# Norm sums of a transformer block: three matmuls on ones, high and low squares, and the tokens' column from the diagonal

**Profiler page.** One profiled execution on the slowest core, in us unless ns is written; L12 is line 12 of the kernel. 1 busy time (PEld: TensorE's weight loads), 2 busy tenths in 40 slices (PEclk: granted clock), 3 DMA queues, 4 the chain that ended last, 5 costly groups with the idle time before them and its releaser, 6 DMA issues.

```text
span 469.3 us, 6022 instructions; the slowest of 8 cores (468.2 to 469.3 us)
## 1 busy us (share of the span) xinstructions
PE 462.6 (99%) x2368; PEld 385.3 (82%) x2368; DVE 331.9 (71%) x331; ACT 290.3 (62%) x317; POOL 0.2 (0%) x4
## 2 busy tenths in 40 slices
PE   9999999999999999999999999999999999999995
PEld 4887888888888888888888999888888788888884
DVE  4794975660577886765635679798954799998973
ACT  5874765152456547553436878778556888777744
POOL 0000000000000000000000000000000000000000
PEclk9999999999999999999999999999999999999999
DMA  7945031214050150525225999999995769999911
GB/s 221 329 130 179 2 123 58 89 32 148 0 180 25 66 180 0 180 90 180 89 91 170 307 345 334 345 336 328 346 330 209 268 214 323 334 338 345 342 77 45
DMA packets 14668, 90.66 MB, mean 193 GB/s; under 512 B 1712, under 2 KB 2224, under 8 KB 4656
## 3 DMA queue, kind: packets, MB, share of 16 engines
q1 hardware_dynamic: 13632, 88.35, 55.8%
q10 hardware_dynamic: 1008, 1.93, 1.3%
HBM read 89.74 MB, written 0.52 MB: 192 GB/s over the span
## 4 chain that ended last, share of the span: by engine, by line
PE 95%; DVE 2%; issue 1%; ACT 1%; ACTq 0%
PE ps L367 53%; PE ps L354 12%; PE ps L391 9%; PE ps L849 6%; PE ps L398 2%; PE ps L550 2%; PE ps L663 1%; PE ps L599 1%; PE ps L539 1%; PE ps L380 1%; DVE sn L1050 1%; PE ps L525 1%; PE ps L793 1%; PE ps L774 1%; PE ps L526 1%
## 5 line engine op out<-in xcount | busy, mean ns | idle before, releaser
L893 DVE TENSOR_TENSOR W_lo<-raw,W_hi 128x2048 fp32r<-128x2048 f32 x77 | 174.8, 2287 | 48.7 <-ACT W_hi L1387 48.6
L1387 ACT ACTIVATE W_hi<-raw 128x2048 fp32r<-128x2048 f32 x77 | 146.5, 1916 | 41.2 <-PE ps L367 30.6
L367 PE MATMUL ps<-W_hi,X_hi 128*128 128x512 f32 x172 | 68.8, 400 | 0.0
L367 PE MATMUL ps<-W_hi,X_lo 128*128 128x512 f32 x172 | 67.2, 391 | 0.0
L367 PE MATMUL ps<-W_lo,X_hi 128*128 128x512 f32 x172 | 67.0, 389 | 0.0
L367 PEld LDWEIGHTS ps<-W_hi,X_lo 128*128 128x128 f32 x172 | 32.3, 188 | 7.1
L367 PEld LDWEIGHTS ps<-W_lo,X_hi 128*128 128x128 f32 x172 | 32.4, 188 | 6.2
L367 PEld LDWEIGHTS ps<-W_hi,X_hi 128*128 128x128 f32 x172 | 32.3, 188 | 6.3 <-issue 0.2
L367 PE MATMUL ps<-W_hi,x2T_hi 128*128 128x512 f32 x88 | 35.2, 400 | 0.0
L367 PE MATMUL ps<-W_hi,x2T_lo 128*128 128x512 f32 x88 | 34.5, 392 | 0.0
L367 PE MATMUL ps<-W_lo,x2T_hi 128*128 128x512 f32 x88 | 34.3, 390 | 0.0
(11 more groups left out here) (251 smaller groups left out, 878.4 us busy)
## 6 DMA issues: line engine op xcount, KB each, us to landing
raw<-weights SPq DMA_DIRECT2D x78, 1024.0 KB, 11.4
x_raw<-x_t SPq DMA_DIRECT2D x3, 1024.0 KB, 12.4
x_raw<-x_t SPq DMA_DIRECT2D x4, 256.0 KB, 6.1
F_raw<-forget SPq DMA_DIRECT2D x1, 576.0 KB, 13.5
X<-x_own ACTq DMA_DIRECT2D x1, 512.0 KB, 10.2
gfin<-g_final_rows ACTq DMA_DIRECT2D x1, 512.0 KB, 10.0
F_raw<-forget SPq DMA_DIRECT2D x1, 448.0 KB, 16.5
mask<-constants ACTq DMA_DIRECT2D x1, 448.0 KB, 3.6
```

Of the source, the lines that this page charges most:

```text
L367: mm = pe.matmul(bank, a(kx + k), w, start=(first and k == 0 and n == 0), stop=(last and k == 3 and n == 2), skip_group_check=True)
L893: dve.tensor_tensor(W_lo[s][:], raw[RAW_SLOT[u]][:], W_hi[s][:].bitcast(F32), ALU.subtract).then_inc(sem["w_lo"], 1)
L1387: return act.activation(dst, src, func, **kw)
```

**Starting point.**

- median of 3 runs: 471.19 us (471.17 to 471.83)
- profiled execution, its own time: 471.12 us
- its span on the slowest core: 469.3 us (cores 468.2 to 469.3)
- TensorE busy: 462.6 us, 99% of the span
- weight loads of TensorE busy: 385.3 us, 82%
- VectorE busy: 331.9 us, 71%
- ScalarE busy: 290.3 us, 62%
- chain that ended last: TensorE 95%, VectorE 2%, issue 1%, ScalarE 1%
- DMA: 90.66 MB, mean 193 GB/s

**Reference program.**

```python
def rms_norm(x, gain):
    xf = x.astype(jnp.float32)
    y = xf * lax.rsqrt(jnp.mean(xf * xf, axis=-1, keepdims=True) + EPS)
    return (y * gain.astype(jnp.float32)).astype(x.dtype)
...
    h = rms_norm(x, g_mix[l])
    q_a, f_a, i_a, o_a, q_b, k_b, v_b = jnp.split(h @ w_in[l], IN_OFFSETS, axis=-1)
    y_a = hgrn2_mixer(q_a, f_a, i_a, o_a, lb_all[l], g_hgrn[l])
    y_b = stick_breaking_mixer(q_b, k_b, v_b)
    gate_a, gate_b = jnp.split(jax.nn.sigmoid(h @ w_gate[l]), 2, axis=-1)
    merged = gate_a * (y_a @ w_proj_a[l]) + gate_b * (y_b @ w_proj_b[l])
    x = x + merged @ w_out[l]
    x = x + cross_attention(rms_norm(x, g_xattn[l]), rms_norm(mem, g_mem[l]),
                            w_xq[l], w_xkv[l], w_xo[l])
    x = x + swiglu(rms_norm(x, g_ffn[l]), w_ffn_in[l], w_ffn_out[l])
return rms_norm(x, g_final)
```

**Change tried.** The matmuls on ones at the start are three in place of seven. The squares' sum `SQ` is split into `SQ_hi` (ScalarE) and `SQ_lo` (VectorE), and the norm sums are four fp32r matmuls on rounded ones, adding both parts. The eight column matmuls for `rtok` and the two for `rmem` are gone: `own_norm` on VectorE multiplies the finished rows `R` and `Rm` by the identity, tile by tile, and sums along the free axis. `rmem` is thus made after the last memory key is evicted. Tiles 2 and 3 of x are loaded by one DMA each; the order of the loads stays.

```diff
--- before.py
+++ after.py
@@ -116,14 +116,14 @@
 V_ALL = 48
 C_IDENT, C_NEGM, C_MASK = 0, 128, 256
 C_ALL = C_MASK + LEVELS * P
-X_PARTS = [(0, 1), (1, 2), (2, 4), (4, 6), (6, 8)]
-X_PART_OF = (0, 1, 2, 2, 3, 3, 4, 4)
+X_PARTS = [(0, 1), (1, 2), (2, 3), (3, 4), (4, 6), (6, 8)]
+X_PART_OF = (0, 1, 2, 3, 4, 4, 5, 5)
 
 SEMS = """
-vec_in ident_in negm_in mask_in xa0_in xa1_in x0_in x1_in x2_in x3_in x4_in f0_in f1_in f2_in f3_in f4_in f5_in
+vec_in ident_in negm_in mask_in xa0_in xa1_in x0_in x1_in x2_in x3_in x4_in x5_in f0_in f1_in f2_in f3_in f4_in f5_in
 raw0_in raw1_in raw2_in raw3_in raw4_in raw5_in raw6_in raw7_in raw8_in raw9_in raw10_in xown_in gfin_in
 f_hi f_lo w_hi w_lo linear_done half_done quarter_done dve_chain act_chain ones_made qz_made rounded
-lb_diff lb_exp x_first_hi x_first_lo x_hi x_lo x_sq_made x_sq norm0_pe r_ready rtok_ready
+lb_diff lb_exp x_first_hi x_first_lo x_hi x_lo x_sq_made x_sq sq_hi sq_lo norm0_pe r_ready rtok_ready
 f_left f_sig f_clamped lf_ready f_scan ep_exp kd_ready kdT_pe kdT_done i_left S_pe S_left
 q_left gate_left sig_q sig_g qbT_pe qb_ready qaT_pe qT_ready
 v_left d_ready e_ready qk_ready s_done pred_done qe_ready xo_made o_done ms_ready rs_ready ya_ready yaT_pe ya_hi ya_lo
@@ -204,6 +204,9 @@
         yaT_hi, yaT_lo = at("yaT_hi", 184, [P, 4, P], F32R), at("yaT_lo", 186, [P, 4, P], F32R)
         ybT_hi, ybT_lo = at("ybT_hi", 207, [P, 4, P], F32R), at("ybT_lo", 209, [P, 4, P], F32R)
 
+        SQ_hi, SQ_lo = at("SQ_hi", 144, [P, T], F32R), at("SQ_lo", 148, [P, T], F32R)
+        ones_r = at("ones_r", 206, [P, P], F32R)
+        diag, mdiag = at("diag", 194, [P, T]), at("mdiag", 144, [P, M])
         SQ, sq = at("SQ", 202, [P, T]), [at(f"sq{i}", 144 + 4 * i, [P, T]) for i in range(4)]
         gates = at("gates", 198, [P, 2 * D])
         R = at("R", 198, [P, T])
@@ -240,7 +243,7 @@
             return ps[:, b:b + 2, :].rearrange("p a b -> p (a b)")
 
         raw_in = [sem[f"raw{i}_in"] for i in range(11)]
-        x_in = [sem[f"x{i}_in"] for i in range(5)]
+        x_in = [sem[f"x{i}_in"] for i in range(6)]
         f_in = [sem[f"f{i}_in"] for i in range(6)]
 
         def raw_arrived(e, u):
@@ -293,7 +296,8 @@
                 sp_.dma_start(F_raw[:, c0:c1], forget_w[P * c0:P * c1].rearrange("(p c) -> p c", p=P)).then_inc(f_in[i], 16)
 
             for i, (k0, k1) in enumerate(X_PARTS):
-                load_forget(i)
+                if i != 3:
+                    load_forget(i - (i > 3))
                 if i < 2:
 
                     sp_.dma_start(x_raw[:, i, 0:HALF], xT[i, :, 0:HALF]).then_inc(sem[f"xa{i}_in"], 16)
@@ -394,7 +398,7 @@
 
 
             pe.wait_ge(sem["ones_made"], 1)
-            for _ in range(7):
+            for _ in range(3):
                 pe.matmul(ps[:, 7, :], ones[:], ones[:, 0:1].broadcast_to([P, HALF]), start=True, stop=True)
 
 
@@ -413,10 +417,12 @@
                         for h in range(3):
                             forget(h, k, n, slice(half, half + 1) if k < 2 else slice(0, 2))
                 if k == 6:
-                    pe.wait_ge(sem["x_sq"], KT - 1)
-                    pe.wait_ge(sem["ones_made"], 1)
-                    for c in range(2):
-                        mm = pe.matmul(ps[:, 6 + c, :], ones[:], SQ[:, c * HALF:(c + 1) * HALF], start=True, stop=True)
+                    pe.wait_ge(sem["sq_hi"], 1)
+                    pe.wait_ge(sem["sq_lo"], 1)
+                    for n, half in enumerate((SQ_hi, SQ_lo)):
+                        for c in range(2):
+                            mm = pe.matmul(ps[:, 6 + c, :], ones_r[:], half[:, c * HALF:(c + 1) * HALF], start=n == 0, stop=n == 1,
+                                           skip_group_check=True)
                     mm.then_inc(sem["norm0_pe"], 1)
             pe.wait_ge(sem["x_hi"], KT)
             pe.wait_ge(sem["x_lo"], KT)
@@ -431,11 +437,6 @@
             for k in range(KT):
                 for n in range(3):
                     mm = forget(3, k, n)
-                if k == 3:
-                    pe.wait_ge(sem["f_left"], 1)
-                    for t in range(8):
-                        own_sum = pe.matmul(ps[:, 1, t:t + 1], SQ[:, t * P:(t + 1) * P], ones[:, 0:1], start=True, stop=True)
-                    own_sum.then_inc(sem["norm0_pe"], 1)
             tick(mm, "f3")
 
             def turn_keys(h):
@@ -445,7 +446,6 @@
                     pe.wait_ge(sem["kdT_done"], h)
                 else:
                     pe.wait_ge(sem["ident_in"], 16)
-                    pe.wait_ge(sem["rtok_ready"], 1)
                 for c in range(PT_N):
                     mm = pe.transpose(ps[:, c // 4, (c % 4) * P:(c % 4 + 1) * P],
                                       kk[h % 2][:, P + c * P:P + (c + 1) * P], ident[:])
@@ -671,10 +671,7 @@
             def memory_sums():
 
                 pe.wait_ge(sem["m_sq"], 2)
-                pe.matmul(ps[:, 4, 0:M], ones[:], Rm[:], start=True, stop=True)
-                for i in range(2):
-                    mm = pe.matmul(ps[:, 0, i:i + 1], Rm[:, i * P:(i + 1) * P], ones[:, 0:1], start=True, stop=True)
-                mm.then_inc(sem["m_sum_pe"], 1)
+                pe.matmul(ps[:, 4, 0:M], ones[:], Rm[:], start=True, stop=True).then_inc(sem["m_sum_pe"], 1)
 
             def memory_keys(j):
 
@@ -730,7 +727,6 @@
             pe.wait_ge(sem["km_left"], 8)
             pe.wait_ge(sem["gate_left"], 4)
             linear(U_WB, ybT_hi, ybT_lo, 0, 5)
-            pe.wait_ge(sem["rmem_ready"], 1)
             linear(U_WB + 1, ybT_hi, ybT_lo, 0, 0, middle=turn_half(0, "merged", "mT_pe", mg, (("ya_lo", HEADS),)), at=3)
 
             def projection(u, name, hi, lo, b0, middles):
@@ -896,7 +892,8 @@
                 return dve.tensor_tensor(dst, src, hi.bitcast(F32), ALU.subtract)
 
 
-            dve.memset(ones[:], 1.0).then_inc(sem["ones_made"], 1)
+            link(dve.memset(ones[:], 1.0))
+            dve.tensor_copy(ones_r[:], ones[:]).then_inc(sem["ones_made"], 1)
             dve.memset(qb_lo[:].bitcast(F32), 0.0).then_inc(sem["qz_made"], 1)
 
             def forget_lo(i):
@@ -941,6 +938,8 @@
             add_square(6)
             add_square(7)
             forget_lo(5)
+            dve.wait_ge(sem["sq_hi"], 1)
+            lo_of(SQ_lo[:], SQ[:], SQ_hi[:]).then_inc(sem["sq_lo"], 1)
             split_lo(U_V)
 
             l0, l1 = vec[:, V_LB0:V_LB0 + 4], vec[:, V_LB1:V_LB1 + 4]
@@ -1004,6 +1003,15 @@
             decayed_key(1)
             split_lo(U_V + 1)
             split_lo(U_QB)
+
+            def own_norm(to, of, at_, n):
+
+                dve.wait_ge(sem["ident_in"], 16)
+                d = at_[:].rearrange("p (t i) -> p t i", i=P)
+                link(dve.tensor_tensor(d, of[:].rearrange("p (t i) -> p t i", i=P), ident[:].unsqueeze(1).broadcast_to([P, n, P]), ALU.mult))
+                return dve.tensor_reduce(to, d, AX_X, ALU.add)
+
+            own_norm(rtok, R, diag, T // P).then_inc(sem["rtok_ready"], 1)
             gate_and_key(2)
             gate_and_key(3)
             decay(2)
@@ -1216,11 +1224,13 @@
             memory_keys_out(6)
             split_lo(30)
             memory_keys_out(7)
+            own_norm(rmem, Rm, mdiag, M // P).then_inc(sem["rmem_ready"], 1)
 
 
             def merge_a(half):
                 cols = slice(half * HALF, (half + 1) * HALF)
                 dve.wait_ge(sem["linear_done"], unit_done(U_WA + half))
+                dve.wait_ge(sem["rmem_ready"], 1)
                 link(dve.tensor_tensor(mg[:, cols], ps[:, (4, 1)[half], :], gates[:, cols], ALU.mult))
 
             def merge_b(half):
@@ -1454,6 +1464,8 @@
             square(6)
             square(7)
             forget_hi(5)
+            act.wait_ge(sem["x_sq"], KT - 1)
+            f(SQ_hi[:], SQ[:]).then_inc(sem["sq_hi"], 1)
             split_hi(U_V)
             for name, c0, dst, w in (("ident_in", C_IDENT, ident[:], P), ("negm_in", C_NEGM, negm[:], P),
                                      ("mask_in", C_MASK, mask[:].rearrange("p a b -> p (a b)"), LEVELS * P)):
@@ -1497,8 +1509,6 @@
             act.preload_act_table_set(LOG_EXP)
             gate_log(0)
             gate_log(1)
-            act.wait_ge(sem["norm0_pe"], 2)
-            rsqrt_mean(rtok, ps[:, 1, 0:8], D, "rtok_ready")
             decay_exp(0)
             decay_exp(1)
             gate_sigmoid(3)
@@ -1655,7 +1665,6 @@
             split_hi(U_KM + 2)
             act.wait_ge(sem["m_sum_pe"], 1)
             rsqrt_mean(Rm[:], ps[:, 4, 0:M], D, "rm_ready")
-            rsqrt_mean(rmem, ps[:, 0, 0:2], D, "rmem_ready")
             act.wait_ge(sem["yaT_pe"], 1)
             for h in range(HEADS):
                 f(yaT_hi[:, h], ps[:, 6, h * P:(h + 1) * P], scale=vec[:, V_HGRN + h:V_HGRN + h + 1]).then_inc(sem["ya_hi"], 1)
@@ -1729,6 +1738,7 @@
 
             def memory_values(half):
                 act.wait_ge(sem["linear_done"], unit_done(U_VM[2 * half + 1]))
+                act.wait_ge(sem["rmem_ready"], 1)
```

**Estimate beforehand.** The prediction took TensorE as the bound, busy 462.6 of 469.3 us. Its terms, 2.2 - 0.5 + 0.8 + 1.8 + 0.35 - 0.4 = 4.2 us saved, gave 467.0 us, between 465.5 and 469.0.

**Effect.** The edit saved 0.81% of the run time.

| | before | after |
|---|---|---|
| executions | 471.17 to 471.83 us | 466.92 and 467.91 us |
| ratio | 1 | 0.9919, 95% interval 0.9902 to 0.9935 |
| profiled execution, its own time | 471.12 us | 467.91 us |
| span of the slowest core | 469.3 us | 466.0 us |
| spans of the other seven | 468.2 to 469.0 us | 463.5 to 464.5 us |

The ratio makes 467.4 us out of 471.22, 3.8 us less. (Two more executions of the changed kernel, 528.28 and 504.31 us, ran slowly on one die each and are left out; such executions are left out in what follows too.)

What follows compares the result with a forecast made beforehand.

Steps and rivals of the forecast that it cites:

- So what counts is TensorE time taken away: Whole kernel: TensorE is busy 462.6 of 469.3 us, so TensorE time removed is gained unless a new wait replaces it.
- Column sums of the tokens, 1.8 us: The tokens' column sums leave TensorE, with VectorE taking the diagonal instead: 1.8 us saved.
- Norm sums in single passes, 0.8 us: Norm sums: four passes of 1.88 us become four single-pass matmuls of at most 0.25 us each, saving 0.8 us.
- Memory sums, 0.35 us: Memory sums on TensorE: about 0.35 us of them leaves.
- A new wait of 0.4 us at the turned keys: VectorE's diagonal, some 2.4 us before ScalarE's eviction of the turned keys, makes a wait near 0.4 us.
- The start, 2.2 less 0.5 us: Three matmuls on ones: real work starts at about 7.5 us instead of 9.77, 2.2 us gained, 0.5 off for the clock.
- The reason given for the 0.5 us: At the start: the clock had not risen at 6.3 us and may now rise later, so 0.5 us is taken off.
- The forecast of 475 us for a clock that stays low through 36 matmuls: First tiles: TensorE idle 6.3 to 7.5 us keeps the clock low, costing 8.2 us, end near 475; slower 0.03.

**Why the prediction came out near, and which step of it was off.**

The kernel went from 471.2 to 467.4 us; 467.0 was predicted. The main cause of the gain is TensorE time taken away where TensorE sets the end: with all seven matmuls on ones kept, the rest of the change alone took 468.34 us, 2.85 less than the kernel before. The shorter start, three matmuls on ones in place of seven, gives the other 0.9 us.

- **"So what counts is TensorE time taken away": held.** TensorE is busy for 98% of the span after, and a core whose clock stays up ends 5.0 us earlier (469.3 to 464.3 us on core 6).
- **Column sums of the tokens, 1.8 us: held.** With them put back on TensorE (and five matmuls on ones) the kernel went from 466.73 to about 468.5 us, by the ratios 1.6 us more; the trace shows 1.85 more between the norm sums and the first turned keys.
- **Norm sums in single passes, 0.8 us: held by the trace.** With the fp32 matmuls put back, the stretch from the norm sums to the first turned keys grew by 0.85 us (26.76 to 27.61 on core 0); the kernel took 467.65 to 468.40 us against 466.35 to 467.11, more by 1.3 us in the ratios, whose intervals overlap. The low part of the squares ended at 35.79 us on core 6, just before TensorE asked at 35.96; on a core that had started at 5.81 us TensorE waited 0.20 us for it.
- **Memory sums, 0.35 us: held by the trace, not run alone.** From the sum's first matmul to the second matmul of the next keys it was 1.00 us before (275.35 to 276.35) and 0.56 after (270.51 to 271.07), 0.44 less on core 6.
- **A new wait of 0.4 us at the turned keys: held where TensorE came early enough, and absent where it mattered.** VectorE's diagonal took 2.48 us (63.25 to 65.73) and held back ScalarE's eviction, which cost core 6 0.36 us of waiting and 0.51 us in all. On core 0, the slowest, TensorE came 2.3 us later and didn't wait there.
- **The start, 2.2 less 0.5 us: the term that was mis-sized; it is worth 0.9 us.** On one core the 2.2 is about right: on core 6 the first real matmul came 2.49 us earlier and the norm sums 2.80. But the time is that of the slowest of eight cores, and on that one the norm sums came 0.07 us earlier (38.38 to 38.31). With three matmuls and nothing else changed, the kernel took 469.3 to 469.6 us when all cores kept their clock, 1.6 to 1.9 less than before, and 470.5 to 471.1 when one or two did not, four executions of six.
- **The reason given for the 0.5 us was not the one that cost time.** It said that the clock might not have risen when the three matmuls end. On six cores it had not: their six passes took 5.49 us. On four of these it rose while TensorE waited for x, and on two, which had no wait, it cost 0.5 us at most (the first group of real matmuls took 1.53 and 1.61 us in place of 1.1). On the slowest core it had risen, since the six passes took 4.73 us there. It fell again after TensorE had waited 2.00 us for x: the granted clock was 0.50 from 8.6 to 11.8 us, which cost 1.6 us. The other core on which it had risen, with six passes in 5.04 us, waited 1.21 us and kept it.
- **What the filler does was then measured.** Five matmuls on ones, which left no core a wait for x in the trace, gave 466.73 us with no core at the lower level. One matmul, with a wait of 4.94 us on the slowest core, gave 469.30 us. TensorE: Matmul & The Clock Gate of the Trainium skill, section "What's actually happening", says that "the default state is throttled, and activity releases the throttle"; the 469.30 us run agrees, since all its cores begin the real work at half speed.
- **The forecast of 475 us for a clock that stays low through 36 matmuls did not come.** The low stretch lasted from 8.6 to about 12 us, some eight matmuls, and cost 1.6 us and not 8.2.

The error of the sum was therefore 0.8 us too much at the start (1.7 for 0.9), against 0.3 too little in the rest (2.55 for 2.85). In the rest the traces give 0.85 + 1.85 + 0.44 = 3.14 us for the three sums. Against them stands a term that the prediction did not have: the rounded ones are made before the first matmul, so that the matmuls on ones begin 0.26 us later (1.05 to 1.31). That leaves 2.9 us, and the wait of 0.4 us that was subtracted doesn't meet the slowest core. The two errors have opposite signs, so it is partly luck that the time lies 0.4 us from the forecast.

**What to carry to other kernels.**

Where TensorE is busy to the end, a small product on it (sums by ones, columns of one element) is worth its time in the trace, and a diagonal or a rounding on an engine with slack can take its place; look at the next eviction on that engine, since the slack is spent once TensorE comes earlier. Filler ahead of the first real matmul should reach until its data is there on the latest core, not on the typical one, and no further: a wait of 2.00 us was followed by a loss of 1.6 us on its core, and with seven matmuls in place of five the kernel took 468.34 us and not 466.73. Work put ahead of the filler, here the rounded ones, counts too. And when the time is the slowest of several cores, size a term by what it does to the slowest, in several executions.

**What the runs showed of the hardware that was not expected.**

- The clock fell after a wait of only 2.00 us, and a little after work had begun again: three matmuls from 8.04 us ran at nearly full speed (0.97 in the record), then those from 8.6 us at 0.50.
- A wait of 1.52 us on a core whose clock had risen (six passes in 4.86 us), in the kernel with three matmuls on ones and nothing else changed, did not lower it. Nor did one of 1.72 us, but there the six passes took 5.45 us, so the clock had hardly risen before it. What decides between 1.52 and 2.00 us, or whether it is the wait alone, was not settled.
- In these traces the clock record reads 1.00 until its first change. At the start TensorE was at the lower level all the same, as the weight loads on ones show, 0.34 us against 0.19 us at the full level. So a mean clock near 1 doesn't exclude it: with one matmul on ones all eight cores began the real work at half rate, and their means were 0.996 to 1.000. These rows are weight loads of the kernel after, core 0:

```profile
2.33 0.34 PEld L402 LDWEIGHTS ps<-ones 128*128 128x128 f32 x1 [0.52 <-issue]
3.18 0.34 PEld L402 LDWEIGHTS ps<-ones 128*128 128x128 f32 x1 [0.52 <-issue]
```

- When the clock rises differs by core and execution: in the kernel before, the first real matmul after the seven on ones stands between 8.38 and 9.77 us. TensorE: Matmul & The Clock Gate of the Trainium skill, section "What's actually happening", describes a transition point that varies from run to run; these starts agree.
- The recorded start of the first fp32r matmul behind an fp32 one lies before the end of the fp32 one: 9.77 us on core 6 before, where the row of the ones ends at 10.33 us. The group took 1.09 us to the next one there, and 0.77 us after a short wait in the kernel after; the difference fits the last fp32 pass, so these rows show no cost of going from one type to the other.
